# Rows of 1/rms made inside the first value slot of an eight-core decoder step, with later loads held behind them

**Profiler page.** The page is one execution under the profiler, slowest core; times in us unless marked ns, Lnnn a source line. Parts: engine busy times, 40 slices in busy tenths (PEclk is TensorE's granted clock), DMA queues, the critical chain, the costliest instruction groups (busy, mean ns, idle before and its releaser), DMA issues.

```text
span 420.9 us, 8403 instructions; the slowest of 8 cores (415.5 to 420.9 us)
## 1 busy us (share of the span) xinstructions
PE 407.9 (97%) x3527; PEld 389.0 (92%) x3527; DVE 186.3 (44%) x477; ACT 128.7 (31%) x271; POOL 37.3 (9%) x73
## 2 busy tenths in 40 slices
PE   8999898999999999999999999999999999999994
PEld 8889897899999999999989987589999999999994
DVE  3893398874111368033277729933311111111123
ACT  4884441542221376224610215421200000000023
POOL 0082000200001023000000004200400000000000
PEclk9999999999999999999999999999999999999999
DMA  7999442006113713343645486999999999998001
GB/s 179 271 312 289 124 120 55 0 0 201 51 50 87 171 51 102 114 132 111 170 144 159 124 269 145 285 308 338 330 335 302 333 342 332 319 303 306 6 2 52
DMA packets 30092, 77.12 MB, mean 183 GB/s; under 512 B 4300, under 2 KB 12201, under 8 KB 29542
## 3 DMA queue, kind: packets, MB, share of 16 engines
q1 hardware_dynamic: 28820, 75.61, 58.4%
q10 hardware_dynamic: 594, 0.80, 0.7%
q0 software_dynamic: 640, 0.16, 0.5%
HBM read 73.60 MB, written 5.06 MB: 187 GB/s over the span
## 4 chain that ended last, share of the span: by engine, by line
PE 77%; SPq 10%; DVE 7%; DMA 2%; ACT 1%; issue 1%; DVEq 0%; ACTq 0%
PE PS L1923 14%; PE PS L1954 12%; PE PS L407 9%; PE PS L409 8%; PE PS L408 8%; PE PS L484 8%; SPq L396 5%; PE PS L1869 4%; DMA bias_by_distance<-bias_by_dist 2%; PE PS L1968 2%; DVE conv_k L783 2%; SPq L1612 1%; PE PS L1743 1%; SPq L587 1%; PE PS L1712 1%
## 5 line engine op out<-in xcount | busy, mean ns | idle before, releaser
L407 PE MATMUL PS<-wv_high,x_low 128*128 128x384 f32 (+1 forms) x168 | 55.2, 328 | 3.1 <-ACT values_attn L508 2.0
L408 PE MATMUL PS<-wv_low,x_high 128*128 128x384 f32 (+1 forms) x168 | 53.6, 319 | 0.0
L409 PE MATMUL PS<-wv_high,x_high 128*128 128x384 f32 (+1 forms) x168 | 53.6, 319 | 0.0
L1923 PE MATMUL PS<-x_scaled,weights 128*128 128x132 f32 x416 | 50.7, 276 | 0.0
L1923 PEld LDWEIGHTS PS<-x_scaled,weights 128*128 128x128 f32 x416 | 48.6, 190 | 0.0
L1938 DVE TENSOR_TENSOR hidden<-hidden_relu 128x132 f32<-128x132 f32 x32 | 9.4, 295 | 84.2 <-ACT hidden_relu L1931 84.2
L409 PE MATMUL PS<-x_high,ring_high 128*128 128x342 f32 (+1 forms) x144 | 46.0, 320 | 0.0
L408 PE MATMUL PS<-x_low,ring_high 128*128 128x342 f32 (+1 forms) x144 | 45.9, 319 | 0.0
L1954 PE MATMUL PS<-hidden,weights 128*128 128x132 f32 x352 | 43.2, 276 | 0.0
L1954 PEld LDWEIGHTS PS<-hidden,weights 128*128 128x128 f32 x352 | 41.3, 190 | 0.0
L484 PE MATMUL PS<-x_own,ring 128*128 128x132 f32 (+1 forms) x320 | 39.2, 277 | 0.0
(11 more groups left out here) (415 smaller groups left out, 660.5 us busy)
## 6 DMA issues: line engine op xcount, KB each, us to landing
weights<-in_w SPq DMA_DIRECT2D x56, 512.0 KB, 13.9
ring<-in_w SPq DMA_DIRECT2D x30, 512.0 KB, 4.8
late_slot<-in_w SPq DMA_DIRECT2D x8, 512.0 KB, 13.3
x_raw<-in_x SPq DMA_DIRECT2D x7, 514.0 KB, 11.8
wv_raw<-in_wv SPq DMA_DIRECT2D x2, 1536.0 KB, 25.2
bias_of_pairs<-bias_by_distance SPq DMA_DIRECT2D x16, 128.0 KB
ak_slot<-in_w SPq DMA_DIRECT2D x4, 512.0 KB, 6.4
bias_pair<-bias_of_pairs SPq DMA_DIRECT2D x4, 512.0 KB, 9.5
```

Of the source, the lines that this page charges most:

```text
L407: pe.matmul(out, ll, rh, start=(n == 0), stop=False)
L408: pe.matmul(out, lh, rl_, start=False, stop=False)
L409: mm = pe.matmul(out, lh, rh, start=False, stop=(n == len(terms) - 1))
L1923: mm = pe.matmul(PS[:, 2 + f % 2, 0:OWN], w[:, k], xg2[:, k, :], start=(k == 0), stop=(k == KD - 1))
```

**Starting point.**

- median of 3 runs: 424.3 us (423.36 to 427.23)
- profiled execution: 422.75 us
- its span, slowest core: 420.9 us (cores 415.5 to 420.9)
- granted TensorE clock: 0.989 to 0.998
- TensorE busy: 407.9 us, 97%
- VectorE, ScalarE, GpSimd busy: 186.3, 128.7, 37.3 us
- DMA: 77.12 MB, mean 183 GB/s

**Computes.**

```python
z = rmsnorm(x, g_mix) @ w_in                 # x * rsqrt(mean(x*x) + EPS) * g_mix
(aq, ak, av, mq, mk, mv, mo, mi, mf, hq, hf, hi, hg) = split(z)
qk, conv_new = causal_conv(concat([mq, mk]), conv_buf, conv_w)   # width 4, then silu
ig, lf = mi + gate_b[0], log_sigmoid(mf + gate_b[1])             # mLSTM gates, 4 heads each
h_m = mlstm_chunked(q, k, v, ig, lf, C0, n0, m0)
s = einsum('bthe,btjhe->bhtj', q, kg) * E ** -0.5 + bias         # sample attention over cache
o = einsum('bhtj,btjhe->bthe', exp(s - m), vg) / l
x = x + concat([attn, mlstm, hgrn]) @ w_out
x = x + square(relu(rmsnorm(x, g_ffn) @ w_up)) @ w_down
```

**Patch.** The sums of squares are made as row tiles (ones as weights, tokens as columns), copied, and transposed back into columns inside the first value slot; the transpose that gives the 1/rms rows follows inside the same slot. The loads of the third value weights, of the own tokens and of the two `hf` chunks wait until the broadcast rows have landed; the splits of the value weights and the spreading of the bias change place in the timeline. The gate weights are copied into one padded block of 36 columns, so that both gates come from one product. The sample attention's bias rows are multiplied in rounded parts, the sample weights are transposed with plain 128x128 transposes, and the transposes of the heads are grouped by size.

```diff
--- before.py
+++ after.py
...
@@ -401,9 +405,9 @@
             q = SPLIT.index(m)
             return [x.rearrange("p (k n) -> p k n", k=KD) for x in (ring_high[q % 2], LOW[SLOT[m][0]][SLOT[m][1]])]
 
-        def product(pe, out, terms):
-
-            for n, (lh, ll, rh, rl_) in enumerate(terms):
+        def product(pe, out, terms, first=0, behind=None):
+
+            for n, (lh, ll, rh, rl_) in list(enumerate(terms))[first:behind]:
                 pe.matmul(out, ll, rh, start=(n == 0), stop=False)
                 pe.matmul(out, lh, rl_, start=False, stop=False)
                 mm = pe.matmul(out, lh, rh, start=False, stop=(n == len(terms) - 1))
@@ -463,12 +467,17 @@
                     pe.wait_ge(on("wv_low"), g + 1)
                 w = V_WIDTH[g]
                 ts = slice(OWN + i * P, OWN + (i + 1) * P)
-                mm = product(pe, PS[:, b, 0:w], [(XH[:, k, ts], XL[:, k, ts], WVH[g][:, k, :], WVL[g][:, k, :]) for k in range(KD)])
+                terms = [(XH[:, k, ts], XL[:, k, ts], WVH[g][:, k, :], WVL[g][:, k, :]) for k in range(KD)]
+                if s == 0:
+                    for n, inner in ((3, squares_T_pe), (6, rstd_rows_pe), (KD, None)):
+                        mm = product(pe, PS[:, b, 0:w], terms, {3: 0, 6: 3, KD: 6}[n], n)
+                        if inner:
+                            inner(pe)
+                else:
+                    mm = product(pe, PS[:, b, 0:w], terms)
             elif kind == "gates":
-                for n in range(2):
-                    ns = slice(256 + HM * n, 256 + HM * (n + 1))
-                    mm = product(pe, PS[0:HM, b, OWN * n:OWN * (n + 1)],
-                                 [(WVH[0][:, k, ns], WVL[0][:, k, ns], XH[:, k, 0:OWN], XL[:, k, 0:OWN]) for k in range(KD)])
+                pe.wait_ge(on("gate_weights"), 3)
+                mm = product(pe, PS[0:32 + HM, b, 0:OWN], [(WGH[:, k], WGL[:, k], XH[:, k, 0:OWN], XL[:, k, 0:OWN]) for k in range(KD)])
             elif kind in ("hf", "ak"):
                 if g == 0:
                     pe.wait_ge(on("ring_low"), SPLIT.index(m) + 1)
@@ -491,8 +500,8 @@
             if kind == "gates":
                 act.wait_ge(on("slot_psum"), s + 1)
                 for n, row in enumerate((GI, GF)):
-                    act.activation(row[:, 0:P], PS[0:HM, s % 2, OWN * n:OWN * n + P], ACT.Copy)
-                    ins = act.activation(row[:, S:NX], PS[0:HM, s % 2, OWN * n + P:OWN * (n + 1)], ACT.Copy)
+                    act.activation(row[:, 0:P], PS[32 * n:32 * n + HM, s % 2, 0:P], ACT.Copy)
+                    ins = act.activation(row[:, S:NX], PS[32 * n:32 * n + HM, s % 2, P:OWN], ACT.Copy)
                 ins.then_inc(on("slot_taken_act"), 1)
             if kind != "v":
                 return
@@ -593,6 +602,9 @@
             sp.dma_start(ident, i_["c_ident"]).then_inc(on("ident_in"), 16)
             sp.dma_start(wv_raw[0], i_["wv0"]).then_inc(loaded("wv", 0)[0], 16)
             sp.dma_start(wv_raw[1], i_["wv1"]).then_inc(loaded("wv", 1)[0], 16)
+
+        def later_loads_sync(sp):
+            sp.wait_ge(on("rstd_ready"), 32)
             sp.dma_start(wv_raw[2], i_["wv2"]).then_inc(loaded("wv", 2)[0], 16)
             sp.dma_start(xg, i_["x"][:, :, 0:NXG].rearrange("k p t -> p k t")).then_inc(loaded("xg", 0)[0], 16)
             load(sp, M_HF)
@@ -650,8 +662,13 @@
             act.wait_ge(on("x_high"), highs_of(KD))
             wv_high(act, 0)
             act.wait_ge(on("squares_psum"), 1)
-            act.activation(rcol[:, 0:NCOL], PS[:, 7, RCOL_AT:RCOL_AT + NCOL], ACT.Sqrt, bias=eps)
-            act.activation(rcol[0:NT, NCOL:], PS[0:NT, 7, RCOL_AT + NCOL:RCOL_AT + NCOL + 1], ACT.Sqrt, bias=eps[0:NT]).then_inc(on("rms"), 1)
+            act.activation(sqsum[0:32, 2 * P:2 * P + NT], PS[0:32, 5, ROW_AT:ROW_AT + NT], ACT.Copy)
+            act.activation(sqsum[:, 0:2 * P].rearrange("p (b t) -> p b t", b=2), PS[:, 6:8, ROW_AT:ROW_AT + P], ACT.Copy)\
+               .then_inc(on("rms"), 1)
+            act.wait_ge(on("squares_psum"), 2)
+            act.activation(rcol[:, 0:NCOL].rearrange("p (b g) -> p b g", b=2),
+                           PS[:, 6:8, ROW_AT:ROW_AT + P].rearrange("p b (g n) -> p b g n", n=32)[:, :, :, 0], ACT.Sqrt, bias=eps)
+            act.activation(rcol[0:NT, NCOL:], PS[0:NT, 5, ROW_AT:ROW_AT + 1], ACT.Sqrt, bias=eps[0:NT]).then_inc(on("rms"), 1)
 
         def flat(ap):
             return ap.rearrange("p k n -> p (k n)")
@@ -696,7 +713,7 @@
                         pe.matmul(bias_part(a), raug, toe_in[:, a * FW // 2:(a + 1) * FW // 2], start=True, stop=True)\
                           .then_inc(on("bias_psum"), 1)
 
-        RCOL_AT, ROW_AT = 480, 344
+        ROW_AT = 344
 
         def tokens_of_column(x, c):
 
@@ -707,27 +724,47 @@
         def squares_pe(pe):
 
             pe.wait_ge(on("squares_added"), KD - 1)
-            for c in range(NCOL + 1):
-                r = P if c < NCOL else NT
-                mm = pe.matmul(PS[0:r, 7, RCOL_AT + c:RCOL_AT + c + 1], tokens_of_column(sqacc, c), ones[:, 0:1], start=True, stop=True)
-            mm.then_inc(on("squares_psum"), 1)
+            for b in range(2):
+                for g in range(4):
+                    pe.matmul(PS[32 * g:32 * g + 32, 6 + b, ROW_AT:ROW_AT + P], ones[:, 0:32], tokens_of_column(sqacc, 4 * b + g),
+                              start=True, stop=True)
+            pe.matmul(PS[0:32, 5, ROW_AT:ROW_AT + NT], ones[:, 0:32], tokens_of_column(sqacc, NCOL), start=True, stop=True)\
+              .then_inc(on("squares_psum"), 1)
+
+        def squares_T_pe(pe):
+            pe.wait_ge(on("ident_in"), 16)
+            pe.wait_ge(on("rms"), 1)
+            for b in range(2):
+                pe.transpose(PS[:, 6 + b, ROW_AT:ROW_AT + P], sqsum[:, b * P:(b + 1) * P], ident)
+            pe.transpose(PS[0:NT, 5, ROW_AT:ROW_AT + 32], sqsum[0:32, 2 * P:2 * P + NT], ident[0:32, 0:32]).then_inc(on("squares_psum"), 1)
 
         def rstd_rows_pe(pe):
-            pe.wait_ge(on("ident_in"), 16)
             pe.wait_ge(on("rcol_ready"), 1)
             pe.transpose(PS[0:NCOL + 1, 2, ROW_AT:ROW_AT + P], rcol, ident).then_inc(on("squares_psum"), 1)
 
         def squares_dve(dve):
-            dve.wait_ge(on("rms"), 1)
+            dve.wait_ge(on("rms"), 2)
             dve.reciprocal(rcol[:, 0:NCOL], rcol[:, 0:NCOL])
             dve.reciprocal(rcol[0:NT, NCOL:], rcol[0:NT, NCOL:]).then_inc(on("rcol_ready"), 1)
 
         def rstd_rows_dve(dve):
-            dve.wait_ge(on("squares_psum"), 2)
-            dve.tensor_copy(rbytile, PS[0:NCOL + 1, 2, ROW_AT:ROW_AT + P]).then_inc(on("rstd_by_tile"), 1)
+            dve.wait_ge(on("squares_psum"), 3)
+            dve.tensor_copy(rbytile, PS[0:NCOL + 1, 2, ROW_AT:ROW_AT + P]).then_inc(on("rcol_ready"), 1)
+
+        def gate_weights_pool(pool):
+            pool.wait_ge(on("mk_psum"), 6)
+            for w in (WGH, WGL):
+                ins = pool.memset(w.bitcast(F32), 0.0)
+            ins.then_inc(on("gate_weights"), 1)
+            pool.wait_ge(on("gate_weights"), 1)
+            pool.wait_ge(on("wv_low"), 1)
+            for w, src in ((WGH, WVH[0]), (WGL, WVL[0])):
+                for n in range(2):
+                    ins = pool.tensor_copy(w[:, :, 32 * n:32 * n + HM], src.bitcast(F32)[:, :, 256 + HM * n:256 + HM * (n + 1)])
+                ins.then_inc(on("gate_weights"), 1)
 
         def rstd_rows_act(act):
-            act.wait_ge(on("rstd_by_tile"), 1)
+            act.wait_ge(on("rcol_ready"), 2)
             act.dma_start(rrow, rbytile).then_inc(on("rstd_stored"), 16)
 
         def rstd_broadcast_act(act):
@@ -801,7 +838,8 @@
                         ins = dve.tensor_tensor(z[:, 134:350], src[:, P:344], rstd[:, P:344], ALU.mult)
                     else:
                         ins = dve.tensor_tensor(z[:, 6 + t0:6 + t1], src, rstd[:, t0:t1], ALU.mult)
-                link(dve, "dve_order", ins)
+                ins.then_inc(on("conv_done"), 1)
+                dve.wait_ge(on("conv_done"), 2 * n + 1)
                 for j in range(3):
                     ins = dve.tensor_copy(z[:, j:j + 1], z[:, 140 - j:141 - j])
                 link(dve, "dve_order", ins)
...
@@ -1555,10 +1593,10 @@
         def _(pe):
             pe.wait_ge(on("heads_scaled"), 2)
             for c in range(4):
-                own, sample = ((hm_own, vs[:, 512:768]) if c < 2 else (hh_own, vs[:, 770:1026]))
-                cs = slice(c % 2 * P, c % 2 * P + P)
-                pe.transpose(PS[:, 6 + c // 3, c % 3 * OWN:c % 3 * OWN + P], own[:, cs], ident)
-                t = pe.transpose(PS[:, 6 + c // 3, c % 3 * OWN + P:c % 3 * OWN + OWN], sample[:, cs], ident[0:NT, 0:NT])
+                pe.transpose(PS[:, 6 + c // 3, c % 3 * OWN:c % 3 * OWN + P], (hm_own, hh_own)[c // 2][:, c % 2 * P:c % 2 * P + P], ident)
+            for c in range(4):
+                at = 512 + 258 * (c // 2) + c % 2 * P
```

(65 more changed lines are left out.)

**After the run.** Run time went down by 0.54%.

The changed kernel took 422.63 us (median of 20 runs, 419.06 upward) against 424.76 us for the kernel before (median of 20, 423.25 upward); the ratio is 0.9946, 95% interval 0.9927 to 0.9965, so 2.3 us (0.54%) faster. Some executions of either kernel, with one die or both at a lower granted clock, are 3 to 14% longer; the medians count them, while ratios, intervals and the means over cores leave them out.

What follows compares the result with a forecast made beforehand. TensorE was taken to bound the kernel almost everywhere, so savings of 3.5 + 1.4 + 1.0 + 0.9 + 0.6 less 1.3 added, about 6.1 us, should reach the end: 418.4 us, range 415.5 to 423.0.

Steps and rivals of the forecast that it cites:

- Early waits: Before the prior keys: TensorE's 4.3 us of waits for value slots and the key convolution, of which 3.5 us would go.
- The gates: Gate matmuls: 48 start 0.06 us apart, 2.9 us in all; half as many save 1.4 us.
- The added work: Wide squares, three more transposes and two round trips to ScalarE and VectorE inside the first slot cost about 1.3 us.
- Attention: Sample attention: bias products save about 1.0 us, sample transposes about 0.9, grouped head transposes perhaps 0.6.
- The gain should live on to the end: Behind 290 us TensorE is busy 125.6 of 131 us while queues have room, so the gain should reach the end.
- The strongest way to a slower end: Third value weights share queues with sixteen bias spreads; ScalarE waits, TensorE loses 9 us or more, 427 us; slower 0.07.

**Why the forecast direction held and the size did not.**

The forecast was 418.4 us, 5.9 us less; measured was a ratio of 0.9946, 2.3 us less. The cause of the shortfall: the early gain came, and was larger than forecast, but the 2.5 us of work taken out of the attention stage did not reach the end. 0.9 us of it arrived at the output projection, and the stretch of the output projection then took 1.7 us longer (22.1 instead of 20.4 us, means over the cores), mostly for pauses of TensorE that waited for its own code: 1.0 us of pauses, 0.3 us of waits for the cached values, 0.2 us for a lower granted clock on one core. With the sample attention's bias rows and transposes and the head transposes put back as they had been, and the early part kept, the kernel took 0.9901 of the time before (0.9873 to 0.993), no longer than with them (0.9946).

**Early waits, forecast 3.5 us: right in cause, somewhat too large.** The forecast said that TensorE's waits for value slots and for the key convolution would mostly go, as the loads queued ahead of the rows of 1/rms are held back. The rows are not stored earlier, in spite of their new place: 37.8 to 40.7 us on the eight cores, against 37.9 to 42.0 before. What the hold changed is the queue: the round trip of the store fell from 5.2 us (39.14 to 44.37) to 1.35 us, and the key convolution starts at 43.5 to 46.7 us instead of 47.5 to 52.5. From the squares to the first prior keys TensorE needs 61.7 us instead of 66.0, 4.4 us less in all, where waits, gates and additions together had been forecast at 3.6. The 4.3 us of waits that the forecast read were those of the slowest core; as the profile counts them they fell from 2.8 to 0.6 us on the mean of the cores, and what the gates and the additions leave of the 4.4 us is 3.0, an estimate. With the loads put back ahead and everything else kept, the kernel took 1.0017 of the time before (0.9982 to 1.0052): without the hold nothing of the gain is left.

**The gates, forecast 1.4 us: right.** 24 products of 0.06 us instead of 48.

**The added work, forecast 1.3 us: too much.** From the first product of the squares to the second value slot TensorE needs 4.9 us before and after (means over the cores). The wide squares are cheaper than the one-column ones, sixteen within 0.5 us (35.88 to 36.34) where eighteen took 1.9 (33.60 to 35.49); the transposes inside the first slot add 0.6 us. Ahead of that slot TensorE now stands 0.3 to 0.7 us for the low parts of the value weights.

**Attention, forecast 2.5 us less: this step failed.** The work did shrink, by 0.7 us for the bias rows, 0.9 for the sample transposes and 0.7 for the head transposes. The forecast took it as time because TensorE was busy throughout; but VectorE was close behind. Between the first scores and the sample transposes its softmax chain leaves hardly a gap (15.9 of 17 us busy on core 0 of the kernel before), and once TensorE was shorter than this chain it waited up to 1.1 us for copies and scalings of attention weights by VectorE and 0.3 us for GpSimd's query blocks. From the first scores to the output projection the cores gained 0.9 us.

**"The gain should live on to the end": this step failed too.** The forecast looked at the stretch behind 290 us, which indeed did not change (122.7 us from the last output matmul to the end in every kernel run), and not at the 20 us before it. There seven of eight cores paused 0.2 to 1.9 us, always after the same matmul, the 14th of 28 in the last values product; four waited 0.2 to 1.0 us for the cached values; and on the slowest core the granted clock stood at 0.83 over 280 to 290 us, right after the pause, so that its next 96 matmuls took 12.8 us instead of 11.1:

```profile
280.00:290.00 10.00, 8.38 (x119) 0.83 1.01 343
```

(The columns are the stretch, its length, TensorE's busy time, the granted clock, the DMA share and GB/s.)

Second, it moved with the count. With the attention and head parts put back, which puts eight matmuls more ahead of it, it came eight matmuls earlier in the work, on one core of sixteen; and 28 tiny products added early took it away from all eight cores and brought the stretch of the output projection from 22.1 to 20.3 us, though the kernel as a whole then took 1.0006 of the time before, as the products cost more at their place.

Third, on all seven cores a packet of the instruction queue starts 2.3 to 2.5 us before the pause ends (283.20 and 285.66 on the slowest core, 281.79 and 284.19, 276.60 and 278.98 on two others); on the core that did not pause it came at 275.72, and TensorE reached the place at 278.91, later than that delay. What differs from run to run is when the packet comes: 2.2 to 5.5 us after the 2,227th matmul in the changed kernel, but 0.9 to 2.9 us after it with the attention and head parts put back, except 5.3 us on the one core that paused. Full queues alone do not explain this, as the DMA share from that matmul to the packet was 0.88 or more in both kernels. With the later loads of the MLP weights held back, which took 0.9873 of the time before (0.981 to 0.9937), the pause shrank to at most 1.1 us, but it still ended 2.4 to 2.5 us after its packet, in nearly empty queues.

The Trainium skill, page "Runtime: NRT & Kernel Launch", section "Instruction fetch mechanics", says that an engine's code comes in blocks of 16 KiB, 256 instructions, fetched over a DMA queue of its own while the block before is executed, and that the cost of crossing a block is mostly hidden. The size agrees with this trace: 28 packets, 0.46 MB, for 3,498 matmuls and as many weight loads, about 250 instructions each. Mostly hidden agrees too, as stops are seen at two of these packets' ends only; but there they reach 1.2 and 1.9 us.

**The strongest way to a slower end, late third value weights: it happened on a small scale.** The forecast feared that ScalarE would wait for these weights, now loaded behind the rows, and cost TensorE 9 us or more. TensorE stood 0.7 to 1.7 us for it on four of eight cores; with these weights loaded early the time was the same (0.9932, 0.9894 to 0.9971).

What stays open: why the packet comes later in the changed kernel; how much of the 1.7 us each of these waits costs in the measured time, since a delay on another core than the slowest does not count; and how the changed kernel would do with the code moved at no cost, because the 28 added products themselves took 3.3 us and the granted clock fell.

**What to carry to other kernels.**

An engine that is busy 97% of the time is not the only limit: before work taken from its queue is counted as time, look in that stage for the next engine's chain and for transfers, and take the gain only up to the smaller of their slacks. When a load is not needed soon, holding it behind a small round trip that others wait for can be worth more than any shortening of the computation (here up to 4 us). And removing instructions anywhere earlier moves the ends of the code's packets; where one falls among dense short instructions, the next packet can come too late. A pause for which the profile names no cause, always behind the same count of instructions, is the sign of it.

**What the runs showed of the hardware that was not expected.**

Products of one column took 0.11 us each (eighteen of them 1.96 us to the last one's end), and so did the 28 products of four columns (3.29 us), while products of 128 columns into four separate groups of 32 output rows came 0.03 us apart on average (sixteen within 0.5 us). Few columns did not make a product cheap: in the first two the weight loads, of 128 columns each, also start 0.11 us apart, and the last load 32 columns of weights each.

The packets of TensorE's code stand among the packets of the core's DMA engines, and it took 2.3 to 2.5 us from such a packet's start until a paused TensorE went on, at a DMA share near 1.00 in the changed kernel and at 0.1 to 0.3 with the later loads of the MLP weights held back.

The granted clock did not follow such a pause alike on all cores: on core 1 it averaged 0.83 over 280 to 290 us, a mean of its two levels, with 1.2 GHz from 286.4 to 289.8 us and 2.4 GHz otherwise, while core 7 paused longer, 1.9 us, and stayed at 1.00. With 28 products of four columns in a row, or right behind them, it fell on all eight cores, to a mean of 0.86 to 0.93 over 36 to 60 us.
